# Two dense blocks in one kernel: a new order of the eight experts with a 32-slot last one, 19 places for expert weights, and the second attention worked head by head

**Profiler page.** One profiled execution on the slowest core, in us unless ns is written; L12 is line 12 of the kernel. 1 busy time (PEld: TensorE's weight loads), 2 busy tenths in 40 slices (PEclk: granted clock), 3 DMA queues, 4 the chain that ended last, 5 costly groups with the idle time before them and its releaser, 6 DMA issues.

```text
span 2439.0 us, 37780 instructions
## 1 busy us (share of the span) xinstructions
PE 2344.7 (96%) x16417; PEld 1731.0 (71%) x16417; DVE 745.0 (31%) x1531; ACT 400.6 (16%) x933; POOL 0.2 (0%) x4
## 2 busy tenths in 40 slices
PE   7999999999999999899999998899999989999997
PEld 5877798889898887479889866754455545556554
DVE  3666246623456621434211533500000000100012
ACT  2315330002030003342001210300000000100002
POOL 0000000000000000000000000000000000000000
PEclk9999999999999999999999999899999999999998
DMA  9871138844757754206533420699989999999993
GB/s 410 333 302 44 64 136 323 297 182 173 323 231 309 281 236 156 87 35 250 225 138 142 169 87 0 262 421 421 333 302 421 421 420 420 420 420 419 420 420 156
DMA packets 69137, 646.85 MB, mean 265 GB/s; under 512 B 7664, under 2 KB 7664, under 8 KB 7792
## 3 DMA queue, kind: packets, MB, share of 16 engines
q1 hardware_dynamic: 68112, 637.73, 65.7%
q10 hardware_dynamic: 864, 6.74, 0.8%
HBM read 643.38 MB, written 1.05 MB: 264 GB/s over the span
## 4 chain that ended last, share of the span: by engine, by line
PE 90%; DVE 3%; DMA 2%; SPq 2%; ACT 2%; issue 1%; ACTq 0%; DVEq 0%
PE psum L822 58%; PE psum L1149 30%; DMA ring<-in_stream 2%; SPq L789 2%; DVE arena L1974 1%; ACT arena L1535 1%; PE psum L826 1%; PE psum L1101 1%; DVE arena L1980 1%; DVE TMP L1974 0%; ACT TMP L1535 0%; ACT consts_sb L1535 0%; DVE rstd L2243 0%; ACT rstd L1535 0%; DVE TMP L1977 0%
## 5 line engine op out<-in xcount | busy, mean ns | idle before, releaser
L822 PE MATMUL psum<-arena,ring 128*128 128x256 f32 (+3 forms) x7056 | 1177.6, 331 | 4.2 <-DVE arena L1974 2.0
L822 PEld LDWEIGHTS psum<-arena,ring 128*128 128x128 f32 (+2 forms) x7056 | 1065.3, 191 | 108.8 <-issue 10.8
L1149 PE MATMUL psum<-ring,arena 128*64 128x256 f32 (+2 forms) x3680 | 358.6, 353 | 7.9 <-DVE arena L1980 3.3
L1149 PEld LDWEIGHTS psum<-ring,arena 128*64 128x64 f32 (+2 forms) x3680 | 222.2, 130 | 147.2 <-issue 67.1
L1149 PE MATMUL psum<-ring,consts_sb 128*64 128x512 f32 (+2 forms) x1280 | 244.1, 525 | 5.1 <-DMA ring<-in_stream 5.0
L1974 DVE TENSOR_TENSOR TMP<-TMP,psum 128x256 f32<-128x256 f32 (+2 forms) x56 | 27.3, 487 | 633.8 <-ACT TMP L1535 633.8
L1980 DVE SCALAR_TENSOR_TENSOR stage_acc<-ring,mod_cols,stage_acc 128x512 f32<-128x512 f32 x273 | 205.2, 752 | 9.7
L1149 PEld LDWEIGHTS psum<-ring,consts_sb 128*64 128x64 f32 (+2 forms) x1280 | 78.7, 131 | 142.8 <-issue 126.6
L1535 ACT ACTIVATE TMP<-psum 128x256 f32<-128x256 f32 (+3 forms) x74 | 35.1, 475 | 817.8 <-PE psum L1149 643.3
L1535 ACT ACTIVATE arena<-psum 128x512 f32<-128x512 f32 (+4 forms) x140 | 69.4, 518 | 400.9 <-PE psum L822 271.3
L1149 PE MATMUL psum<-arena 128*64 128x256 f32 (+2 forms) x1104 | 109.6, 353 | 3.4 <-ACT consts_sb L1535 1.8
(11 more groups left out here) (187 smaller groups left out, 1256.0 us busy)
## 6 DMA issues: line engine op xcount, KB each, us to landing
ring<-in_stream SPq DMA_DIRECT2D x135, 2048.0 KB, 8.6
ring<-in_stream SPq DMA_DIRECT2D x264, 1024.0 KB, 24.8
arena<-in_stream SPq DMA_DIRECT2D x54, 1024.0 KB, 24.9
stage_acc<-in_stream SPq DMA_DIRECT2D x18, 1024.0 KB, 25.3
arena<-in_tables ACTq DMA_DIRECT2D x2, 1024.0 KB, 4.9
R<-in_tables ACTq DMA_DIRECT2D x1, 1536.0 KB, 6.1
consts_sb<-in_consts SPq DMA_DIRECT2D x1, 1182.0 KB, 42.5
arena<-in_x_t ACTq DMA_DIRECT2D x1, 1024.0 KB, 17.0
```

The source lines that it names most:

```text
L822: ins = eng.matmul(out, lhsT, rhs, start=start, stop=stop)
L1149: ins = eng.matmul(out, lhsT, rhs, start=start, stop=stop)
```

**Old kernel.**

| | before |
|---|---|
| time, median of 3 | 2439.54 us (2438.78 to 2440.58) |
| profiled execution, own time | 2440.82 us |
| its span in the profile | 2439.0 us |
| TensorE (PE) busy | 2344.7 us, 96% |
| VectorE (DVE) busy | 745.0 us, 31% |
| ScalarE (ACT) busy | 400.6 us, 16% |
| chain that ended last | PE 90%, DVE 3%, DMA 2%, SP queue 2%, ACT 2% |
| HBM read | 643.38 MB |
| GB/s in slices 22 to 40 of 40 (61 us each) | 142 169 87 0 262 421 421 333 302 421 421 420 420 420 420 419 420 420 156 |

**Task.**

```python
def mla_keys_values(kv_in, kv_norm, kv_up, ang):
    ...
    kv = (rms_norm_2(kv_lat, kv_norm) @ kv_up).reshape(b, n, MLA_HEADS, QK_NOPE + V_HEAD)
    k_nope, v = kv[..., :QK_NOPE], kv[..., QK_NOPE:]
...
def attend(q, k, v):
    s = jnp.einsum('bqhd,bkhd->bhqk', q, k).astype(jnp.float32)
    p = jax.nn.softmax(s, axis=-1).astype(v.dtype)
    return jnp.einsum('bhqk,bkhd->bqhd', p, v)
...
def moe_swiglu(h, router_w, wg, wu, wd):
    ...
    top_v, top_i = lax.top_k(logits, TOP_K)
    gates = jax.nn.softmax(top_v, axis=-1)
    combine = jnp.sum(jax.nn.one_hot(top_i, N_EXPERTS, ...) * gates[..., None], axis=1)
    for e in range(N_EXPERTS):
        out = out + combine[:, e:e + 1] * swiglu(t, wg[e], wu[e], wd[e])
```

**Modification.** Four things change. The experts' seats: the full seat and its loop move from second to seventh place, a "three" takes the second, and the last becomes "quarters", with 32 slots and four column quarters side by side. The places for weight parts become 19, and the five beside the ring are each filled when their buffer's last reader is done rather than all after the last token transposes. The keys' products and the values of the attention are put side by side in column halves. The attention's order goes by heads: two scores, then two transposes of the head before, then the values of the head before that.

```diff
-KIND = [SPLIT, FULL, SPLIT, SPLIT, THREE, SPLIT, THREE, SPLIT]
-BY_SIZE = [7, 0, 3, 4, 1, 5, 2, 6]
-SLOTS = {FULL: P, THREE: HALF + QUARTER, SPLIT: HALF}
+KIND = [SPLIT, THREE, SPLIT, SPLIT, THREE, SPLIT, FULL, QUARTERS]
+BY_SIZE = [7, 1, 3, 4, 2, 5, 0, 6]
+SLOTS = {FULL: P, THREE: HALF + QUARTER, SPLIT: HALF, QUARTERS: QUARTER}
+COLUMNS = {FULL: 512, THREE: T + P, SPLIT: T, QUARTERS: P}
...
-LOOP_AT = 1
-TWICE = [0, 4]
+LOOP_AT = 6
+TWICE = [0, 1]
...
-PLACES = 2 * RING + 4
+PLACES = 2 * RING + 5
...
+def mla_order():
     out = []
+    for h in range(MH + 2):
+        if h < MH:
+            out += [("mla_scores", 2 * h), ("mla_scores", 2 * h + 1)]
+        if 1 <= h <= MH:
+            out += [("mla_turn", 2 * h - 2), ("mla_turn", 2 * h - 1)]
+        if h >= 2:
+            out.append(("mla_value", h - 2))
     return out
...
-        moe_extra = [region(1), region(3), region(6), stage_acc[:, 0:PART]]
+        moe_extra = [stage_acc[:, 0:PART], region(3), region(6), region(1), R[:, 1024:3072]]
...
                 elif n < PLACES:
-                    sp.wait_ge(product_ready, made("tokens", 3))
+                    freed = [(s.sem("conv_done"), len(conv_users)), (product_ready, made("kim", 3)), (product_ready, made("ssq", 10)),
+                             (product_ready, made("tokens", 3)), (s.sem("items_ready"), 1)]
+                    sp.wait_ge(*freed[n - 2 * RING])
...
+                                    elif kind is QUARTERS:
+                                        for c in range(4):
+                                            mm_plain(b[quarters[c], 0:P], XG[:, k, 0:QUARTER], w[:, at + c * P:at + (c + 1) * P], first, last,
+                                                     done if c == 3 else None)
...
-                            if kind is THREE:
+                            if kind in (THREE, QUARTERS):
                                 for f in range(2 * part, 2 * part + 2):
-                                    h = ht[:, 2 * P + f * QUARTER:2 * P + (f + 1) * QUARTER]
+                                    h = ht[:, COLUMNS[kind] - P + f * QUARTER:COLUMNS[kind] - P + (f + 1) * QUARTER]
...
-            for h in range(MH):
-                b = bank("knope", h)
+            for j in range(MH // 2):
+                b = bank("knope", j)
                 for k in range(2):
-                    at = (2 * h + k) * NOPE
-                    mm(b[0:NOPE, :], wkn[:, at:at + NOPE], KVL[:, k, :], k == 0, k == 1, "product_ready" if k else None)
+                    for i in range(2):
+                        at = (2 * (2 * j + i) + k) * NOPE
+                        mm(b[i * NOPE:(i + 1) * NOPE, :], wkn[:, at:at + NOPE], KVL[:, k, :], k == 0, k == 1,
+                           "product_ready" if i and k else None)
...
                     for kt in range(4):
-                        mm(b[0:VH, 0:P], VM[:, kt, h * VH:(h + 1) * VH], mla_pt[:, u % 2, kt * P:(kt + 1) * P],
-                           kt == 0, kt == 3, "product_ready" if kt == 3 else None)
+                        for a in range(2):
+                            mm(b[a * VH:(a + 1) * VH, 0:P], VM[:, kt, u * VH:(u + 1) * VH],
+                               mla_pt[:, (2 * u + a) % 4, kt * P:(kt + 1) * P], kt == 0, kt == 3,
+                               "product_ready" if a and kt == 3 else None)
```

More of the change, by code:

```diff
@@ L56 @@
 THREE = "three"
-KIND = [SPLIT, FULL, SPLIT, SPLIT, THREE, SPLIT, THREE, SPLIT]
-BY_SIZE = [7, 0, 3, 4, 1, 5, 2, 6]
-SLOTS = {FULL: P, THREE: HALF + QUARTER, SPLIT: HALF}
+QUARTERS = "quarters"
+KIND = [SPLIT, THREE, SPLIT, SPLIT, THREE, SPLIT, FULL, QUARTERS]
+BY_SIZE = [7, 1, 3, 4, 2, 5, 0, 6]
+SLOTS = {FULL: P, THREE: HALF + QUARTER, SPLIT: HALF, QUARTERS: QUARTER}
+COLUMNS = {FULL: 512, THREE: T + P, SPLIT: T, QUARTERS: P}
 ROOM = [SLOTS[k] for k in KIND]
@@ L491, in nsa_unit @@
     return m, half, g, 4 * g + m % 4, a
-def attention_order(tag, units):
+def mla_order():
     out = []
[L497 to L503, removed]
+    for h in range(MH + 2):
[5 more added lines that the diff above has]
+            out.append(("mla_value", h - 2))
     return out
@@ L527, in product_list @@
     out += [("qssq", 0), ("kvssq", 0), ("krot", 0)]
-    out += [("qh", j) for j in range(4)] + [("knope", h) for h in range(MH)] + [("vm", j) for j in range(4)]
+    out += [("qh", j) for j in range(4)] + [("knope", j) for j in range(MH // 2)] + [("vm", j) for j in range(4)]
     out += [("qrot", j) for j in range(4)] + [("poold", 0), ("poold", 1), ("poolo", 0), ("poolo", 1)]
-    out += attention_order("mla", 2 * MH)
+    out += mla_order()
     out += [("mixout", 0), ("mixout", 1), ("mean_first", 0), ("mixout", 2), ("ssq_first", 8), ("mixout", 3)]
@@ L674, in build @@
         nsa_pt = region(1).rearrange("p (a n) -> p a n", a=4)
-        mla_pt = R[:, 1024:2048].rearrange("p (a n) -> p a n", a=2)
+        mla_pt = R[:, 1024:3072].rearrange("p (a n) -> p a n", a=4)
         HCX = feat(region(2))
@@ L722, in build @@
         before, head = small[:, 396:396 + SEATS], small[:, 406:408]
-        assert SEATS <= 10 and 1204 + ROWS * COLS * SPARE <= 3072
+        assert SEATS == 10 and ROWS == 14 and COLS == 7
         runs_at = small[:, 408:408 + SPARE]
[L725 to L733, removed]
+        seat = R[:, 0:SEATS * 6].rearrange("p (i c) -> p i c", c=6)
+        both = R[:, 60:60 + SPARE * COLS].rearrange("p (i c) -> p i c", c=COLS)
+        table = R[:, 186:186 + ROWS * COLS].rearrange("p (i c) -> p i c", c=COLS)
+        in_row = R[:, 288:288 + ROWS * SPARE].rearrange("p (r i) -> p r i", i=SPARE)
+        larger = R[:, 560:624].rearrange("p (i e) -> p i e", e=EXPERTS)
+        in_front = R[:, 640:640 + SEATS * SEATS].rearrange("p (i e) -> p i e", e=SEATS)
+        at_place = R[:, 740:740 + SEATS * 8].rearrange("p (i e) -> p i e", e=EXPERTS)
+        seat_parts = R[:, 820:820 + SEATS * 48].rearrange("p (i c e) -> p i c e", c=6, e=EXPERTS)
+        row_parts = R[:, 1300:1300 + ROWS * COLS * SPARE].rearrange("p (r c i) -> p r c i", c=COLS, i=SPARE)
         place_now, place_hi = small[:, 496:500], small[:, 500:502]
@@ L1040, in gather @@
                                      sel[:, a, :], a == 0, a == 1, "moe_gathered" if k == 3 and a else None)
+            read_by_turn = []
             lo, hi = slice(0, HALF), slice(HALF, P)
@@ L1098, in expert @@
                         eng.wait_ge(s.sem("moe_h"), upto(FEJ, u + 1))
-                        turns = {FULL: 4, THREE: 3, SPLIT: 2}[kind]
+                        turns = COLUMNS[kind] // P
                         for f in range(turns):
@@ L1102, in expert @@
                                                 moe_h[:, u % 2, f * P:(f + 1) * P], ident)
-                            if f == 0 and q < FEJ:
+                            if q < FEJ and turns == 1:
+                                read_by_turn.append(used)
+                            elif f == 0 and q < FEJ:
                                 ins.then_inc(s.sem(used), 1)
@@ L1121, in expert @@
                                     mm_plain(s.psum[:, 5, :], h, right, first, last, done)
-                                else:
+                                elif kind is not QUARTERS:
                                     h = ht[:, (f % 2) * P + (f // 2) * HALF:(f % 2) * P + (f // 2 + 1) * HALF]
@@ L1137, in expert @@
                         if a == 0:
-                            eng.wait_ge(s.sem("moe_y"), upto(2, 2 if kind is THREE else n + 1))
+                            eng.wait_ge(s.sem("moe_y"), upto(2, 2 if kind in (THREE, QUARTERS) else n + 1))
                         if kind is not SPLIT:
@@ L1149, in mm_plain @@
                 ins = eng.matmul(out, lhsT, rhs, start=start, stop=stop)
+                if signal is None and read_by_turn:
+                    signal = read_by_turn.pop()
                 if signal:
@@ L1389, in _ @@
             state["tile"] += 14
-            for name, u in attention_order("mla", 2 * MH):
-                h, a = u // 2, u % 2
+            for name, u in mla_order():
                 b = bank(name, u)
                 if name == "mla_scores":
+                    h, a = u // 2, u % 2
                     if u == 0:
                         eng.wait_ge(s.sem("k_filled"), MH)
-                        eng.wait_ge(*drained("knope", MH - 1))
+                        eng.wait_ge(*drained("knope", MH // 2 - 1))
                         eng.wait_ge(*drained("vm", 3))
@@ L1405, in _ @@
                 else:
-                    eng.wait_ge(*drained("mla_turn", u))
+                    eng.wait_ge(*drained("mla_turn", 2 * u + 1))
                     for kt in range(4):
-                        mm(b[0:VH, 0:P], VM[:, kt, h * VH:(h + 1) * VH], mla_pt[:, u % 2, kt * P:(kt + 1) * P],
-                           kt == 0, kt == 3, "product_ready" if kt == 3 else None)
+                        for a in range(2):
+                            mm(b[a * VH:(a + 1) * VH, 0:P], VM[:, kt, u * VH:(u + 1) * VH],
```

(37 more changed lines are left out.)

**Predicted.** TensorE and the weight transfers were taken to bound the experts in turns, TensorE the work after the attention. From 2439.5 us, 12 for the attention and 17 for the experts were subtracted: 2410 us, range 2397 to 2424.

**After the run.** Faster: a run takes 1.1% less time than it did.

The changed kernel takes 2412.28 us (median of 4, 2410.71 to 2414.65) against 2439.16 us for the kernel before on the same chip (2436.73 to 2440.58). The ratio is 0.989, with a 95% interval of 0.9878 to 0.9902: 27 us faster. The profiled execution took 2411.68 us.

The account below looks back on a forecast made before the run.

Parts of the forecast that it names:

- Attention, forecast 12 us: In the attention, keys and values side by side save 7 and 5 us, and all 12 us carry through.
- the 8 possible: In the attention's loop, the most the values side by side could save: 8 us, of which 5 were expected.
- the attention's saving carries through: After the attention all work is TensorE's, so its 12 us saving reaches the kernel's time in full.
- Experts, forecast 17 us: In the expert stage, last accumulation at 2394 against 2411 us: 17 us saved, not the 32 that shorter blocks promise.
- The forecast's way: Experts: first four stream-bound to about 1960 us, three TensorE-bound to 2328, then 23 unloaded parts taking 57 us to 2385.
- The 19th place, forecast 2.5 us: In the expert stage, one more place for a weight part is worth 2.5 us, already within the experts' sum.
- The full expert still idles the transfers, just later.: In the seventh seat the full expert still idles transfers; given beside the experts' 17 us instead of 32.
- The way to the other side: Seventh-largest expert holds more than 32 tokens: a further full run of 155 us, about 2565 us; chance of slower 0.10.

**Why the prediction was right.**

The forecast was 2410 us, and 2412 was measured. The sum held because two terms missed in opposite directions, 5 us too little for the attention and 6 too much for the experts; that it came within 2 us is luck, while the mechanism forecast for the experts is the one that the runs show.

**The main cause of the outcome.** Of the 27 us, 15 come from the attention (11 to 19 by the interval) and 12 from the experts. With the attention's part alone the kernel took 2424.1 us against 2439.2, with the expert stage (from the first expert's first product to the last expert's first accumulation) unchanged, 842.9 against 843.0 us. The other 12 us come only when the full expert's late seat and the last expert's 32 slots meet. With the attention changed, the kernel took 2422.1 us with the late seat but a 64-slot last expert, 2423.0 with the 32 slots but the full expert second, and 2412.3 with both.

**Attention, forecast 12 us, measured 17 in the timeline.** The keys' products were to save 7 us by standing side by side and saved 6.85 (20.95 to 14.10 us for the stretch). The loop was to save 5, all from the values, cut down from the 8 possible on the argument that a head's softmax takes nearly as long as the shortened TensorE work. It went from 44.7 to 34.45 us, 10.2 us less. With the values put one after the other but the order kept, it took 40.0 us. So the values side by side gave 5.5 us, near the 5. The step that failed is that the sum put the order by heads at nothing: it gave 4.7 us. And the reason for the cut is not what the trace shows: in the middle of the loop TensorE waits for nothing under either order, and a head takes 5.02 us in the kernel before, 4.68 with the new order alone and 3.82 in the changed kernel, a saving of 0.86 us from the values, or 6.9 over eight heads; ScalarE was busy for 26.2 of the loop's 34.45 us. By the same rounds the order saves 0.34 us a head, some 2.7 us in all; most of the other 2 us lie at the loop's start, where the kernel before ran at a granted clock of 0.50 to 0.71 from 1034 to 1038 us and the new order alone at 1.00 throughout. That is one profile each, so how much of the 4.7 us the order owns beyond 2.7 is open.

**That the attention's saving carries through, forecast and shown.** The weight stream resumes only as the first expert reads its parts, so an earlier start moves the whole stage: 842.9 us with the attention's part alone against 843.0 before.

**Experts, forecast 17 us, measured 11 in the stage.** The forecast's way was: four experts bound by the stream, three by TensorE, and the last by the 23 parts that the full expert's buffers can't hold. The trace follows it. TensorE waits for parts in the fourth seat (up to 14.52 us idle on VectorE per block instead of 10.44) and in the last, and in the three seats between it needs 368.1 us (1943.62 to 2311.75) where 368 were forecast. The sizes were off at the two ends. The first four experts took 394.8 us against 392. The last took 69.4 against 66: 23 of its parts had yet to land at its start, just as forecast, but all places were full then, the transfers stood at 0 GB/s from 2310 to 2312 us, and a place came free only when the last expert had begun to read. The first of the 23 landed 6.5 us after its start and the last 62.6 us after it, not 57.

**The 19th place, forecast 2.5 us, measured nothing in the stage.** With 18 places filled as before the stage took 832.2 us, as with 19. The place itself works: with it the last expert took 69.4 us, without it 70.8. But its request comes only after the routing tables, and the refilling of the ring waits behind it in the queue: the stream resumed 5.25 us after the first product instead of 2.0, and the first four experts took 394.8 us instead of 393.4. With the full expert second, where the places fill again behind the restart, the 19 places and early fills shortened the stage up to the fourth expert's first accumulation by 2.15 us (416.0 against 418.2), near the forecast 2.5.

**"The full expert still idles the transfers, just later."** The sentence was right: 292 to 369 GB/s near its end against 303 in the second seat. But read as "so its seat is worth little", it fails: putting the full expert back in the second seat cost 10.7 us by the medians (2423.0 against 2412.3). The full expert is the only one whose TensorE time (155 us) exceeds its transfer (105 us) by enough to fill all places, and that stock is worth what the next expert can do with it. Put second, the stock is used up by the two splits behind it, which need 85 us of TensorE for 105 us of transfer each, and the fourth seat waits for weights under either order. In front of the 32-slot expert it left 23 parts to come instead of 30 with the full expert second; TensorE ran 42.9 us before the first missing part, against 29.6, and the last expert took 69.4 us against 81.8. As a split (64 slots) behind the late full seat it took 82.2 us and waited for no transfer.

**The way to the other side** in the forecast was that the seventh-largest expert holds more than 32 tokens, which would have brought a further full run. It did not: the timeline has one full expert of seven blocks.

**Column parts side by side.** Gate and up of one block take 14.00 us in the full expert, 7.13 in a split and 3.70 with four quarters, a factor of 3.8. The Trainium skill, "TensorEngine Tiling (Array Packing)", section "Theoretical Speedup", gives up to 2x for dimensions to 64 and up to 4x to 32; the trace agrees.

**What to carry to other kernels.**

When a stage alternates between two bounds, a slow unit of work builds a stock of loaded data, and the stock is worth only as much as the next unit can outrun the stream: put the cheapest unit right behind the dearest, and expect neither move to pay alone. Before a deeper buffer is counted on, see when its extra place becomes free and what is queued behind its request; here the wait for it held up the restart of the stream and cost in the fourth seat what the place won in the last. An engine that is nearly as busy as TensorE (26.2 of 34.45 us here) need not bind: lay the engines' times of one round side by side before a saving is cut down, and give a new order of the work a term of its own in the sum.

**What the runs showed of the hardware.**

- While the last expert waits for transfers, TensorE's granted clock falls: after two waits of 1.4 us for a part (ended at 2357.08 and 2359.54 us) it is 0.50 from 2360 to 2365 us and 0.67 from 2360 to 2370, a mean of the levels 1.2 and 2.4 GHz. The placing products behind it take 4.33 us, where the full expert's, also eight records of 512 columns, took 3.60 at 1.00. The tail from the first accumulation to the end of the span is 27.5 to 29.3 us in the four profiles with 32 slots (28.8 in the changed kernel) and 26.1 to 27.8 us in the three with 64, some 1 us more on the mean; that the clock is the cause of it is not shown. The Trainium skill, "TensorE: Matmul & The Clock Gate", section "HAM oscillation", tells of the clock falling between bursts that wait for transfers; the trace agrees, though its waits (0.5 to 1.4 us) are shorter than those of the page's example.
- At the end of the stream parts land at the old pace while the transfers' share is already falling: with the full expert second the last wait for a part ended at 2383.72 us, and the windows show 270 GB/s from 2370 to 2380 us and 38 after. What holds the last parts back is open.
- In the 32-slot expert TensorE stands still six times for up to 1.8 us without a releaser ("issue"), 8.2 us in all. They cost nothing that the trace shows here, since the transfers run at 415 to 424 GB/s meanwhile (2320 to 2355 us) and TensorE waits for parts behind them anyway; their cause is open.
